# State-space outputs computed with the chunks as stationary operand and turned by TensorE; state-space inputs written to memory unnormalised during the feed-forward block

## The chip, the cores and the metric

The kernel runs on one core of one Trainium2 chip. The metric is the device time of one execution in microseconds (us). Float32 data is used throughout; the dense products split each operand into a high part (a 32-bit type that TensorE multiplies in one pass, `fp32r`) and a low part, and add three products.

## The reference

One inference step of a small decoder trunk with two layers, for 512 prompt tokens and 8 single-token samples (520 columns), width 1024. Every layer is "half feed-forward, mixer, half feed-forward". The change touches the first layer's mixer, a diagonal state-space model (S5), and what stands just before and after it:

```python
x = x + FFN_RES * swiglu(rmsnorm(x, ffn_norm[layer, 0]), ...)     # "ffn00" below
h = rmsnorm(x, mix_norm[layer])
# s5_mixer: 64 groups of 16 channels, 64 complex states per group
x_re, x_im = einsum('bngc,gpc->bngp', ug, bb_re), einsum(..., bb_im)
s_re, s_im = associative_scan(combine, (l_re, l_im, x_re, x_im))    # s[n] = lam*s[n-1] + x[n]
y = einsum('bngp,gcp->bngc', s_re, c_re) - einsum('bngp,gcp->bngc', s_im, c_im)
y = gelu(y + d * uf)
out = (y @ w_glu_v) * sigmoid(y @ w_glu_g)                          # "glu" below
```

## The kernel before, in words

Columns are tokens and partitions are channels: `x` is 128 partitions by 8 tiles by 520 columns. The instruction streams of the engines (TensorE, VectorE, ScalarE, GpSimd, and SyncE, which only issues DMAs) are written by hand and joined by semaphores, so the order within a stream is the order of the program, and an instruction that waits holds up all behind it.

The state-space layer works on chunks of L = 8 tokens: 64 chunks of 8. Its steps, in order:

1. `ffn00` ends with eight dense products ("down" products, tile d = 0 to 7), each followed by an update of `x[:, d]` on VectorE (L1876) and a square on ScalarE for the norm. Then come the sum of squares, a root on ScalarE (`std`, L994), a reciprocal on VectorE (L1557) and a spread of it over the partitions by TensorE (L2358). Beside these VectorE and TensorE prepare the tables of the state-space layer (`ctc`, the tap products), and DMAs on ScalarE's queue write and reread the table `wsh`.
2. Inputs. VectorE multiplies each tile of `x` by gain and norm and reorders its columns by step in the chunk (`u`, L1971). SyncE sends each tile to memory (`rows_out`) and brings it back with partitions (channel of the group, step) as `ush` (`rows_in`). GpSimd does the same for the 8 samples, which become 8 more columns of `ush` (L3322, L3324).
3. `chunk_inputs(t)`, t = 0 to 7 (L2717): weights `wsh` (64 columns) times `ush` (64 chunks and 8 samples) give each chunk's contribution to the state; ScalarE copies them out (L1239 to L1241).
4. `chunk_scan` on VectorE, in two halves of 16 pairs of groups: ten steps over the whole half (L674, L677, L678), then four blocks of four pairs (L696, L702, L705); each block raises `s_sc` by one, and one tile's states are then complete. `beside(step)` puts other VectorE work between the steps.
5. `sample()`: the outputs of the 8 samples (L2756), after GpSimd's sums over `sn` (L3331 to L3335).
6. `outputs(t)`, t = 0 to 7: weights `tsh` (128 columns, the taps) and `ctc` (128 columns, 64 partitions) stay in the array, and the 64 chunks of a group stream through (L2736, L2742). The result has partitions (step, channel). `gelu(t)` on ScalarE, then a DMA to memory on ScalarE's queue, and eight small DMAs back (four from SyncE in `gate_rows`, four from GpSimd, L3342), so that partitions are channels again; then `hi_out` (ScalarE, L1269) and `lo_out` (VectorE, L1995) split it into `xh` and `xl`.
7. The "glu" products: per tile d one of values and one of gates, each 8 tiles of depth by 6 matmuls of 260 columns (L2332). The first (d = 0, values) takes up its k-th depth tile when `xl_rdy` says that tile k of the outputs is split.

`ush` lies where the glu weights' buffers `wh`, `wl` lie, so their first weights can be split (`his` on ScalarE, `los` on VectorE) only when the outputs no longer need `ush`. `tsh` lies where `wsh` lies, so its loads (`tap_rows` on SyncE) wait for the chunk inputs. `keep_busy` is a product of 512 columns whose result nobody reads. A turn is a transpose of 128x128 on TensorE (L2345).

Of the kernel before, what the change touches and what calls it, by code (L numbers as in the profile page):

```python
# [112 lines left out]
SB_RMS, SB_TAPS, SB_STATE = 1, 2, 3  # L113
YS_BANK, TURN_BANK, FIN_BANK = 7, 6, 2
# [142 lines left out]
def yoco_step(nc, inp, out):  # L257
# [6 lines left out]
    with ctx:  # L264
# [19 lines left out]
        with ExitStack() as s:  # L284
            ush, = take(s, ("ush", [P, NG, XW], F32))
# [13 lines left out]
        with ExitStack() as s:  # L299
            bp, tmpc, lamc = take(s, ("bp", [P, KD, L, 2, NS], F32), ("tmpc", [P, 2, 2, KD * NS], F32),  # L300
                                  ("lamc", [P, 2, KD, NS], F32))
            with ExitStack() as a:
                xin, xsin, grow = take(a, ("xin", [P, 4, D], F32), ("xsin", [NB, D], F32),
                                       ("grow", [P, P], F32))
            with ExitStack() as a:
                h0, = take(a, ("h0", [P, 2 * HF, TOK], F32R))
            with ExitStack() as a:
                u, xs, sn, ct0 = take(
                    a, ("u", [P, KD, TOK], F32), ("xs", [P, 2, NPAIR, NBK, NB8 + 1], F32),
                    ("sn", [P, 2, NPAIR, NB], F32), ("ct0", [P, 2, KD, P], F32))  # L310
# [56 lines left out]
        xsm = tb[:, 0, 0:2 * NPAIR * NB].rearrange("p (r n b) -> p r n b", r=2, n=NPAIR)  # L367
# [24 lines left out]
        def plane(j):  # L392
# [3 lines left out]
        dr_u, dr_w, dr_y = (nc.dram_tensor(n, shape, F32).ap() for n, shape in (  # L396
            ("s5_u_rows", (KD, P // GC, GC, L, NCH)), ("s5_w_rows", (KD, P // GC, GC, L, 2 * NS)), ("s5_y_rows", (KD, L, GC, P // GC, NCH))))
# [3 lines left out]
        def y_ps(t):  # L401

            a = 2 * (t % 4)
            return ps[:, a:a + 2, 0:QP * NCH].rearrange("p h (q n) -> p h q n", q=QP)

        def yr(t):

            return (ta[:, t % 2, 0:SEQ], yr2[:, t % 2, :])[t // 2 % 2]
# [53 lines left out]
        now = {"hi": 8, "lo": 2, "used": 4, "up": 1, "xh": 8, "xl": 1, "xf": 1, "ev": 1, "ps": 1, "ph": 1, "hh": 1, "hl": 0, "sum": 11,  # L462
               "add": 8, "seed": 8, "p5": 3, "u2": 0, "sg": 8, "h": 8, "in": (IN_0, IN_0)}
# [195 lines left out]
        def chunk_scan(own, tt, tmp, lo, hi, done, beside=None):  # L659
# [6 lines left out]
            def block(m, b0, b1):  # L666

                return xs[:, :, lo:hi, 0, b0 + 1:b1 + 1] if m == NBK - 1 else xs[:, :, lo:hi, m + 1, b0:b1]
# [12 lines left out]
            for m in range(1, NBK):  # L681
                advance(block(m, 0, NB8), block(m - 1, 0, NB8), mu[:, 0], NB8)
# [3 lines left out]
            for s, coef in ((1, mu[:, NBK - 1]), (2, mu2[:, 0]), (4, mu2[:, 1])):  # L686
                advance(block(NBK - 1, s, NB8), block(NBK - 1, 0, NB8 - s), coef, NB8 - s)
# [28 lines left out]
        def _(sp):  # L716
# [75 lines left out]

            sp.wait_ge(w_used, at["glu"])
            for r, nm_ in enumerate(("re", "im")):
# [3 lines left out]

            def rows_out(t):

                sp.wait_ge(s_u, t + 1)
                sp.dma_start(dr_u[t].rearrange("g c i n -> (g c) (i n)"), u[:, t, 0:SEQ]).then_inc(r_out[t % 2], 16)

            def rows_in(t):

                sp.wait_ge(r_out[t % 2], R_0[t % 2] + 16 * (t // 2 + 1))
                if t >= 2:
                    sp.wait_ge(r_in[t % 2], 16 * (t // 2))
                sp.dma_start(ush[:, 8 * t:8 * t + 8, 0:NCH], dr_u[t].rearrange("g c i n -> (c i) g n")).then_inc(r_in[t % 2], 16)

            for t in range(KD):
                rows_out(t)
                if t >= 1:
                    rows_in(t - 1)
                if t == 3:
                    sp.wait_ge(s_kd, 1)
                    sp.dma_start(dr_k.rearrange("t g c e o -> (g c) t (e o)")[:, :, (L - 1) * GC:(2 * L - 1) * GC],
                                 ktc.rearrange("p t j c -> p t (j c)")).then_inc(r_tap, 16)
            rows_in(KD - 1)

            def tap_rows(half):

                sp.wait_ge(s_x, KD // 2 * (half + 1))
# [10 lines left out]
            def gate_rows(t):  # L834

                sp.wait_ge(r_out[t % 2], R_0[t % 2] + 16 * (KD // 2 + t // 2 + 1))
                sp.wait_ge(r_in[t % 2], 16 * (KD // 2 + L // 2 * (t // 2)))
                if t >= 4:
                    sp.wait_ge(xl_rdy, GEN["glu"] + t - 3)
                for j in range(L // 2):  # L840
                    sp.dma_start(yr(t)[:, NCH * j:NCH * j + NCH], dr_y[t, j].rearrange("c g n -> g c n")).then_inc(r_in[t % 2], 16)

            for t in range(KD - 1):
                gate_rows(t)
            load(b + 2, b % 2, gv[:, :, P:2 * P], KD)
            gate_rows(KD - 1)
# [100 lines left out]
        def _(act):  # L947
# [227 lines left out]
            def ffn_first():  # L1175
# [7 lines left out]
                for half in range(2):  # L1183
# [11 lines left out]
                    for d in range(KD):  # L1195
# [37 lines left out]
            def chunk_inputs(t):  # L1233

                act.wait_ge(s_x, t + 1)
                x_ps = ps[:, QP * (t % 2):QP * (t % 2) + QP, 0:2 * XW].rearrange("p q (r w) -> p r q w", r=2)
                for r in range(2):
                    x_b = x_ps[:, r, :, 0:NCH].rearrange("p q (b m) -> p q m b", m=NBK)
                    run(xs[:, r, QP * t:QP * t + QP, 1:NBK, 0:NB8], x_b[:, :, 0:NBK - 1, :], ACT.Copy)  # L1239
                    run(xs[:, r, QP * t:QP * t + QP, 0, 1:NB8 + 1], x_b[:, :, NBK - 1, :], ACT.Copy)  # L1240
                run(xsm[:, :, QP * t:QP * t + QP, :], x_ps[:, :, :, NCH:XW], ACT.Copy).then_inc(s_xe, 1)  # L1241

            act.wait_ge(rb_rdy, NORM["s5"])
            run(rbc[:, 0:SEQ].rearrange("p (i c) -> p c i", i=L), ps[:, 6, :].rearrange("p (c i) -> p c i", i=L), ACT.Copy)
            run(rbc[:, SEQ:TOK], ps[:, 7, 0:NB], ACT.Copy).then_inc(s_sb, 1)
            act.wait_ge(s_e, 3 + KD)
            run(ktc.rearrange("p t j c -> p (t j c)").rearrange("p (b m) -> p b m", b=2), ps[:, 0:2, :], ACT.Copy).then_inc(s_sb, 1)
            act.wait_ge(s_tr, 1)
            run(s0[:, :, :, :], ps[:, 5, :].rearrange("p (r b n) -> p r n b", r=2, b=NB), ACT.Copy).then_inc(s_sb, 1)
            for t in range(KD):  # L1250
                chunk_inputs(t)

            def gelu(t):

                act.wait_ge(s_yp, t + 1)
                if t == 0:
                    act.wait_ge(s_sn, 1)
                else:
                    act.wait_ge(r_out[t % 2], R_0[t % 2] + 16 * (KD // 2 + t // 2))
                run(tb[:, t % 2, 0:SEQ].rearrange("p (q h n) -> p h q n", q=QP, h=2), y_ps(t), ACT.Gelu_apprx_tanh).then_inc(xn_rdy, 1)  # L1260
                act.wait_ge(xn_rdy, XN["glu"] + t + 1)
                act.dma_start(dr_y[t].rearrange("j c g n -> (j c) (g n)"), tb[:, t % 2, 0:SEQ]).then_inc(r_out[t % 2], 16)

            def hi_out(t):
# [2119 lines left out]
```

## Time and profile before

| | before |
|---|---|
| median of 3 runs | 2057.05 us (2052.8 to 2058.31) |
| profiled execution, its own time | 2054.37 us |
| its span, first to last instruction | 2052.7 us |
| mean granted TensorE clock | 0.974 |
| TensorE busy | 1997.8 us, 97% of the span |
| VectorE, ScalarE, GpSimd busy | 1284.7, 810.6, 153.3 us |

The span is what the rows below are placed in: "433.29" is 433.29 us after the first instruction. The granted clock is a share of TensorE's full 2.4 GHz: 1.00 is that level, 0.50 is its other level, 1.2 GHz. A matmul's recorded duration contains the way through the array; how fast matmuls follow each other is read from a group's length divided by its count. One float32 matmul of the program is two instructions in these rows; a dense `fp32r` one and a turn are one. The end of the time is the end of TensorE's work on the last feed-forward block, so the state-space stage counts by when the dense products after it can run.

### The profile page before, as it was taken

Reading aid. Unit: us, or ns where it says so; the run is one execution under the profiler, and the core shown is the slowest. Engines: PE = TensorE matmul, PEld = TensorE weight load, DVE = VectorE, ACT = ScalarE, POOL = GpSimd, SP = SyncE. Lnnn points to the kernel's source line nnn. Section 1 sums busy time; section 2 is a strip of 40 time slices with the busy share of each in tenths; the row PEclk is TensorE's granted clock in tenths of the full one; section 3 lists DMA queues with packets and bytes.
Section 4 is the critical chain, followed back from the end, with each engine's and each line's share of the span. In section 5 each row is a group of like instructions: output and inputs, shape, how many; then the busy total and the mean of one; then the engine's idle time right before and its main releaser. Section 6 shows DMA issues by size and latency. Waiting matters only on the chain.

```text
span 2052.7 us, 41181 instructions
## 1 busy us (share of the span) xinstructions
PE 1997.8 (97%) x17318; PEld 1909.5 (93%) x17318; DVE 1284.7 (63%) x1797; ACT 810.6 (39%) x1255; POOL 153.3 (7%) x264
## 2 busy tenths in 40 slices
PE   8999999969999999999999999999999999999999
PEld 7999999958999999999999999998566799999998
DVE  5445476776348848566785775754774438657474
ACT  5222222221225525344452443544664335435252
POOL 3002002022100000000000000000036200000000
PEclk9999999975899999999999999999999999999999
DMA  6332234873342223331423232232146532322322
GB/s 148 88 97 85 81 92 117 241 155 89 109 154 83 83 83 124 99 97 53 134 95 121 86 111 77 82 105 57 42 130 169 172 103 83 124 83 91 116 73 73
DMA packets 266160, 215.75 MB, mean 105 GB/s; under 512 B 45572, under 2 KB 238626, under 8 KB 265986
## 3 DMA queue, kind: packets, MB, share of 16 engines
q1 hardware_dynamic: 253312, 190.15, 31.4%
q10 hardware_dynamic: 5970, 12.50, 1.9%
q0 software_dynamic: 6704, 10.63, 1.9%
q8 instruction: 128, 2.10, 0.4%
q14 instruction: 46, 0.38, 0.1%
HBM read 197.38 MB, written 12.43 MB: 102 GB/s over the span
## 4 chain that ended last, share of the span: by engine, by line
PE 90%; DVE 5%; ACT 3%; issue 2%; DMA 1%; SPq 0%; ACTq 0%; DVEq 0%; POOLq 0%
PE ps L2403 25%; PE ps L2332 25%; PE ps L2431 24%; PE ps L2345 3%; PE ps L2736 1%; PE ps L2742 1%; PE ps L2839 1%; PE ps L2945 1%; PE ps L2978 1%; PE ps L3101 1%; PE ps L3150 1%; PE ps L3115 1%; PE ps L2922 1%; DVE xl L1571 1%; DVE wl L1620 0%
## 5 line engine op out<-in xcount | busy, mean ns | idle before, releaser
L2332 PE MATMUL ps<-xh,wh 128*128 128x260 f32 x1120 | 296.2, 286 | 1.8 <-DVE xl L1571 1.4
L2332 PE MATMUL ps<-xl,wh 128*128 128x260 f32 x1120 | 292.2, 283 | 0.0
L2431 PE MATMUL ps<-xoh,wh 128*128 128x260 f32 x992 | 281.7, 284 | 1.3 <-DVE sq L1787 1.3
L2431 PE MATMUL ps<-xoh,wl 128*128 128x260 f32 x992 | 281.5, 284 | 0.0
L2431 PE MATMUL ps<-xol,wh 128*128 128x260 f32 x992 | 281.0, 283 | 0.0
L2403 PE MATMUL ps<-xh,wh 128*128 128x260 f32 x872 | 229.0, 284 | 0.7 <-DVE wl L1620 0.7
L2403 PE MATMUL ps<-xl,wh 128*128 128x260 f32 x872 | 227.1, 283 | 0.0
L2332 PE MATMUL ps<-xh,wl 128*128 128x260 f32 x1120 | 226.1, 284 | 0.0
L1041 ACT ACTIVATE wh<-rw 128x1024 fp32r<-128x1024 f32 (+1 forms) x135 | 138.8, 1029 | 218.6 <-PE ps L2403 151.7
L2332 PEld LDWEIGHTS ps<-xh,wh 128*128 128x128 f32 x1120 | 212.2, 189 | 6.7 <-issue 4.0
L964 ACT ACTIVATE wh<-raw 128x1024 fp32r<-128x1024 f32 (+1 forms) x90 | 100.5, 1116 | 285.3 <-PE ps L2332 267.8
L2332 PEld LDWEIGHTS ps<-xl,wh 128*128 128x128 f32 x1120 | 211.6, 189 | 0.4 <-issue 0.4
L1620 DVE TENSOR_TENSOR wl<-rw,wh 128x1024 fp32r<-128x1024 f32 (+1 forms) x135 | 160.4, 1188 | 67.3 <-ACT wh L1041 67.2
L2431 PE MATMUL ps<-xoh,third 128*128 128x260 f32 x1040 | 198.7, 284 | 0.6 <-DVE sq L1787 0.6
L2431 PEld LDWEIGHTS ps<-xoh,wh 128*128 128x128 f32 x992 | 186.9, 188 | 1.6 <-DVE wl L1620 1.6
L2431 PEld LDWEIGHTS ps<-xol,wh 128*128 128x128 f32 x992 | 187.2, 189 | 0.0
L2431 PEld LDWEIGHTS ps<-xoh,wl 128*128 128x128 f32 x992 | 187.1, 189 | 0.0
L2403 PE MATMUL ps<-xh,wl 128*128 128x260 f32 x872 | 175.7, 283 | 0.0
L1531 DVE TENSOR_TENSOR wl<-raw,wh 128x1024 fp32r<-128x1024 f32 (+1 forms) x92 | 120.6, 1311 | 86.0 <-ACT wh L964 78.3
L2332 PEld LDWEIGHTS ps<-xh,wl 128*128 128x128 f32 x1120 | 173.0, 189 | 0.0
L2403 PEld LDWEIGHTS ps<-xh,wh 128*128 128x128 f32 x872 | 164.6, 189 | 1.8 <-DVE wl L1620 1.2
L2431 PEld LDWEIGHTS ps<-xoh,third 128*128 128x128 f32 x1040 | 164.9, 188 | 0.8 <-DVE third L1620 0.8
(534 smaller groups left out, 4258.3 us busy)
## 6 DMA issues: line engine op xcount, KB each, us to landing
rw<-ffn_w_gate SPq DMA_DIRECT2D x33, 1024.0 KB, 5.4
rw<-ffn_w_up SPq DMA_DIRECT2D x33, 1024.0 KB, 8.3
rw<-ffn_w_down SPq DMA_DIRECT2D x12, 2048.0 KB, 8.1
raw<-ffn_w_gate SPq DMA_DIRECT2D x22, 512.0 KB, 3.8
raw<-ffn_w_up SPq DMA_DIRECT2D x22, 512.0 KB, 3.8
raw<-ffn_w_down SPq DMA_DIRECT2D x16, 704.0 KB, 4.9
rw<-ffn_w_down SPq DMA_DIRECT2D x6, 1536.0 KB, 6.7
cb<-cache_ckv SPq DMA_DIRECT2D x72, 128.0 KB, 3.9
```

Source lines behind the costliest of these rows:

```text
L964: run(wh[par_][:, 0:size], raw[par_][:, 0:size], ACT.Copy).then_inc(w_hi, 1)
L1041: run(as_slot(name, slot_h(name, n), n), raw_of(name, n), ACT.Copy).then_inc(z_hi, 1)
L1531: tt(wl[par_][:, 0:size], raw[par_][:, 0:size], wh[par_][:, 0:size], ALU.subtract).then_inc(w_lo, 1)
L1571: stt(xl[:, k, :], x[:, k, :], gain[:, g + k:g + k + 1], xh[:, k, :], ALU.mult, ALU.subtract).then_inc(xl_rdy, 1)
L1620: tt(as_slot(name, slot_l(name, n), n), raw_of(name, n), as_slot(name, slot_h(name, n), n), ALU.subtract).then_inc(z_lo, 1)
L2332: got = mm(ps[0:width, bank + half, 0:HALF], w[par_][:, k * width:k * width + width], src[:, k0 + k, half * HALF:half * HALF + HALF], star ...
L2345: return nc.tensor.transpose(dst, src, ident[0:rows, 0:rows])
L2403: got = mm(ps[:, bank + half, T0], w[:, cols], src_[:, k, half * HALF:half * HALF + HALF], start=first and m == 0 and s == 0, stop=last an ...
L2431: got = mm(ps[:, bank + mat, T0], w[:, cols], src[:, j, k, :], start=first and k == 0 and m == 0 and s == 0, stop=k == 3 and m == 1, skip_ ...
L2736: mm(ps[:, 2 * (t % 4) + h, q * NCH:q * NCH + NCH], tsh[:, g, :, :].rearrange("p j c -> p (j c)"), ush[:, g, 0:NCH], start=q == 0, stop=Fa ...
L2742: got = mm(ps[:, 2 * (t % 4) + h, q * NCH:q * NCH + NCH].rearrange("p (b m) -> p b m", m=NBK), ctc[rows, r, n, :, :].rearrange("p j c -> p ...
L2839: got = mm(ps[:, 2 * (i % 2) + half, 0:HALF], cols, src[:, k, half * HALF:half * HALF + HALF], start=k == 0 and o == 0 and s == 0, stop=k ...
```

## The change

Inputs: `x` times gain, without the norm, is reordered and sent to memory while `ffn00` still runs, by ScalarE for tiles 0 to 6 (`rows_out`, with the DMA on ScalarE's queue) and by VectorE and SyncE for tile 7. SyncE reads the tiles back when the last dense product of `ffn00` is done. VectorE then multiplies each tile of `ush` by the chunk's norm (`row_rstd`, made from the spread norm by a product and a reduction). The chunks now stand in the order in which the scan keeps them. The 8 samples get a tile `usm` of their own, with the last chunk as ninth column, and products of their own (`sample_inputs`, 9 columns). Their two DMAs move from GpSimd's queue to ScalarE's. The sums over `sn` stay on GpSimd, but start after the carried states were turned, which is now after the chunk inputs.

Outputs: `outputs(s)`, s = 0 to 3, does two tiles at once: the 64 chunks are the stationary operand (64 columns) and the 128 columns of `tsh` or `ctc` stream; tile e of the pair goes to partitions 64e and up. The result has chunks as partitions. `gelu(s)` (two instructions) reorders on the way out, `turned_rows(s)` turns eight blocks of 128x128 back on TensorE, and `hi_out`/`lo_out` split two tiles per instruction straight from PSUM. The way through memory is gone. The first glu product is cut up (`gate_values`), and 15 `keep_busy` products are put into TensorE's stream.

```diff
@@ ScalarE, in ffn00's second half, after the square of tile d
+                            if d < KD - 1:
+                                rows_out(d)
+            def rows_out(d):
+                if d >= 2:
+                    act.wait_ge(r_out[d % 2], R_0[d % 2] + 16 * (d // 2))
+                own(run(ta[:, d % 2, 0:SEQ].rearrange("p (i m b) -> p i m b", i=L, m=NBK),
+                        x[:, d, 0:SEQ].rearrange("p (b m i) -> p i m b", m=NBK, i=L), ACT.Copy,
+                        scale=gain[:, GAIN["s5"] + d:GAIN["s5"] + d + 1]))
+                act.dma_start(dr_u[d].rearrange("g c i n -> (g c) (i n)"), ta[:, d % 2, 0:SEQ]).then_inc(r_out[d % 2], 16)
@@ VectorE, after ffn00's last update (tile 7), then after the norm
+                            ts(ta[:, d % 2, 0:SEQ].rearrange("p (i m b) -> p i m b", i=L, m=NBK), x[:, d, 0:SEQ].rearrange("p (b m i) -> p i m b", m=NBK, i=L),
+                               gain[:, GAIN["s5"] + d:GAIN["s5"] + d + 1], None, ALU.mult).then_inc(s_us, 1)
...
-            for k in range(KD):
-                stt(u[:, k, 0:SEQ].rearrange("p (i c) -> p i c", i=L), x[:, k, 0:SEQ].rearrange("p (c i) -> p i c", i=L),
-                    gain[:, GAIN["s5"] + k:GAIN["s5"] + k + 1], rbc[:, 0:SEQ].rearrange("p (i c) -> p i c", i=L), ALU.mult, ALU.mult).then_inc(s_u, 1)
+            own(tt(by_own, ps[:, 6, :].rearrange("p (n i) -> p n i", i=L), own_step.unsqueeze(1).to_broadcast([P, NCH, L]), ALU.mult))
+            own(V.tensor_reduce(row_rstd.rearrange("p (m b) -> p b m", m=NBK), by_own.rearrange("p (b m) i -> p b m i", m=NBK), AX.X, ALU.add))
+            tt(us[:, :, :], us[:, :, :], ps[:, 7, 0:NB].unsqueeze(1).to_broadcast([P, KD, NB]), ALU.mult).then_inc(s_us, 1)
+            for t in range(KD):
+                dve.wait_ge(r_in[t % 4], RI_0[t % 4] + 16 * (t // 4 + 1))
+                tt(ush[:, place(t), :], ush[:, place(t), :], row_rstd.unsqueeze(1).to_broadcast([P, 8, NCH]), ALU.mult).then_inc(s_u, 1)
@@ ScalarE
             for t in range(KD):
                 chunk_inputs(t)
+                if t == 1:
+                    act.wait_ge(r_w, RW_0 + 32)
+                    act.wait_ge(s_ct, 1)
+                    act.dma_start(usm[L - 1:P:L, :, 0:NB], dr_us.rearrange("t g c b -> c (t g) b")).then_inc(r_w, 16)
+            def gelu(s):
+                act.wait_ge(s_yp, s + 1)
...
+                for h in range(2):
+                    run(rows[:, h], ps[:, y_bank(s) + h, :].rearrange("p (q j c) -> p q j c", q=QP, j=L), ACT.Gelu_apprx_tanh).then_inc(xn_rdy, 1)
+            def hi_out(s):
+                act.wait_ge(s_tp, s + 1)
+                run(pair_of(xh, s), pair_ps, ACT.Copy).then_inc(xh_rdy, 2)
@@ VectorE, beside the second half of the scan
             def first_tiles(step):
-                if step in (6, 9):
-                    lo_out((6, 9).index(step))
+                if step == 3:
+                    lo_out(0)
+                elif step == 7:
+                    lo_out(1)
+                elif step == 8:
+                    new_low(0)
+                    los(g0)
@@ TensorE
+            def outputs(s):
+                pe.wait_ge(s_sc, 2 * s + 2)
...
+                            mm(ps[NCH * e:NCH * e + NCH, bank + h, q * P:q * P + P], ush[:, place(t).start + n, :],
+                               tsh[:, 8 * t + n, :, :].rearrange("p j c -> p (j c)"), start=q == 0, stop=False, skip_group_check=True)
...
+                        for h, e in ((0, 0), (1, 1), (0, 1), (1, 0)):
+                            rows, n = slice(NS * h, NS * h + NS), QP * (2 * s + e) + q
+                            got = mm(ps[NCH * e:NCH * e + NCH, bank + h, q * P:q * P + P], xsr[rows, n, r, :, :].rearrange("p m b -> p (m b)"),
+                                     ctc[rows, r, n, :, :].rearrange("p j c -> p (j c)"), start=False, stop=r == 1, skip_group_check=True)
             for t in range(KD):
                 chunk_inputs(t)
+            carried_turns()
+            for t in range(KD):
+                sample_inputs(t)
+            pe.wait_ge(s_xe, KD)
+            for j in range(4):
+                keep_busy(TURNED_BANK + j % 2)
             sample()
-            for t in range(KD):
-                outputs(t)
+            for j in range(3):
+                keep_busy(TURNED_BANK + j % 2)
+            for s in range(2):
+                outputs(s)
+                turned_rows(s)
+            pe.wait_ge(w_lo, g0 + 1)
+            pe.wait_ge(s_q7, 1)
+            gate_values(0, KD // 2)
+            for j in range(8):
+                keep_busy(y_bank(1) + j % 2)
+            outputs(2)
+            turned_rows(2)
+            outputs(3)
+            pe.wait_ge(s_q7, 2)
+            gate_values(KD // 2, KD - 2)
+            turned_rows(3)
+            gate_values(KD - 2, KD).then_inc(w_used, 1)
```

The small remainder: SyncE's `tap_rows` wait for the sample inputs as well, the final states of the prompt are made by four small GpSimd instructions, and the DMAs of the samples' final states move from ScalarE's queue to SyncE's.

## Rows read from the trace of the kernel before

**Rows 1.** The page: each engine's busy time, share of the span, instructions.

```profile
PE 1997.8 (97%) x17318; PEld 1909.5 (93%) x17318; DVE 1284.7 (63%) x1797; ACT 810.6 (39%) x1255; POOL 153.3 (7%) x264
```

**Rows 2.** The chain that ended last, 395 to 545 us: start, length, what.

```profile
424.92 3.37 DMA s_new_rows<-u
428.58 4.51 DMA ush<-s_new_rows
...
524.61 2.11 DMA s_y_rows<-tb
...
528.61 2.90 DMA yr<-s_y_rows
...
532.95 12.11 PE ps L2332 x99
```

**Rows 3.** Windows of 2 us: length, busy PE, PEld, DVE, ACT, POOL, clock, DMA.

```profile
428.00:430.00 2.00, 0.00 (x0) 0.00 (x0) 2.00 (x3) 0.00 (x0) 1.36 (x2) 0.55 0.82 230
...
438.00:440.00 2.00, 1.97 (x55) 1.81 (x51) 0.00 (x0) 1.24 (x8) 0.00 (x0) 0.89 0.75 209
...
462.00:464.00 2.00, 2.00 (x12) 2.00 (x11) 1.90 (x7) 0.77 (x2) 0.00 (x0) 0.50 1.20 217
```

**Rows 4.** TensorE's timeline, 396 to 560 us: start, length, instructions, idle before.

```profile
423.98 0.65 PE L2345 MATMUL ps<-cst,sn 128*128 128x128 f32 x4
424.48 1.02 PE L2670 MATMUL ps<-x,cst 128*128 128x512 f32 x2
...
441.36 1.22 PE L2717 MATMUL ps<-ush,wsh 128*64 128x72 f32 x32 [1.40 <-DMA ush<-s_u_rows]
...
461.12 3.68 PE L2736 MATMUL ps<-ush,tsh 128*128 128x64 f32 x16 [3.92 <-DVE xs L705]
464.73 3.68 PE L2742 MATMUL ps<-xs,ctcw 64*128 64x64 f32 x32
...
524.09 3.43 PE L2670 MATMUL ps<-x,cst 128*128 128x512 f32 x4
...
533.53 0.40 PE L2332 MATMUL ps<-xh,wl 128*128 128x260 f32 x2
```

**Rows 5.** VectorE's timeline, 395 to 545 us.

```profile
417.29 0.70 DVE L1876 SCALAR_TENSOR_TENSOR x<-ps,x 128x520 f32<-128x520 f32 x1 [1.58 <-PE ps L2332]
...
420.38 0.97 DVE L1557 RECIPROCAL rstd<-sd 128x130 f32<-128x130 f32 x1 [0.56 <-ACT sd L994]
...
441.03 0.76 DVE L674 TENSOR_TENSOR stmp<-mu,xs 128x256 f32<-128x256 f32 x2 [7.36 <-ACT tb L1241]
...
453.03 1.63 DVE L674 TENSOR_TENSOR stmp<-mu,xs 128x224 f32<-128x224 f32 x2
...
468.56 0.76 DVE L674 TENSOR_TENSOR stmp<-mu,xs 128x256 f32<-128x256 f32 x2
...
484.69 0.69 DVE L1995 TENSOR_TENSOR xl<-ta,xh 128x512 fp32r<-128x512 f32 x1 [4.16 <-ACT xh L1269]
...
491.90 0.69 DVE L1995 TENSOR_TENSOR xl<-ta,xh 128x512 fp32r<-128x512 f32 x1 [2.39 <-ACT xh L1269]
...
519.11 1.22 DVE L1531 TENSOR_TENSOR wl<-raw,wh 128x1024 fp32r<-128x1024 f32 x1
```

**Rows 6.** ScalarE's timeline, 395 to 545 us.

```profile
395.99 1.38 ACT L964 ACTIVATE wh<-raw 128x1408 fp32r<-128x1408 f32 x1 [10.72 <-DMA raw<-ffn_w_down]
...
422.93 1.09 ACT L1244 ACTIVATE rbc<-ps 128x512 f32<-128x512 f32 x1 [2.59 <-PE ps L2358]
...
424.12 1.02 ACT L1247 ACTIVATE sq<-ps 128x1024 f32<-128x1024 f32 x1
...
468.45 0.60 ACT L1260 ACTIVATE tb<-ps 128x512 f32<-128x512 f32 x1 [5.67 <-PE ps L2742]
```

**Rows 7.** GpSimd's timeline, 395 to 545 us.

```profile
431.47 2.63 POOL L3331 TENSOR_TENSOR kpT<-lst,tb 128x256 f32<-128x256 f32 x2
...
452.69 1.42 POOL L3335 TENSOR_TENSOR sn<-sn,tb 128x512 f32<-128x512 f32 x1 [17.24 <-ACT tb L1241]
```

More of the change, by code:

```diff
@@ L832, in _ @@
             tap_rows(1)
[L834 to L844, printed above, removed]
+            sp.wait_ge(s_fe, 1)
+            for r in range(2):
+                for j in range(2):
+                    sp.dma_start(out[4 + r][0].rearrange("b (n h) p -> n b (h p)", h=2)[16 * j:16 * j + 16],
+                                 sn[:, :, :, :].rearrange("p r n b -> p (r n b)")[:, (2 * r + j) * P:(2 * r + j + 1) * P]).then_inc(s_fo, 16)
             load(b + 2, b % 2, gv[:, :, P:2 * P], KD)
-            gate_rows(KD - 1)
             load(b + 3, (b + 1) % 2, gg[:, :, P:2 * P], KD)
@@ new lines, in sample_inputs @@
+            def sample_inputs(t):
+                if t == 0:
+                    pe.wait_ge(s_ct, 2)
+                    pe.wait_ge(r_w, RW_0 + 48)
+                for q in range(QP):
+                    for r in range(2):
+                        for h in range(2):
+                            c = (QP * t + q) * (NB + 1)
+                            got = mm(ps[NS * h:NS * h + NS, r, c:c + NB + 1], wsh[:, 8 * t + 2 * q + h, r * NS:r * NS + NS],
+                                     usm[:, 8 * t + 2 * q + h, :], start=True, stop=True, skip_group_check=True)
+                got.then_inc(s_x, 1)
@@ new lines, in turned_rows, with gate_values @@
+            def turned_rows(s):
+                pe.wait_ge(xn_rdy, XN["glu"] + 2 * s + 2)
+                if s >= 1:
+                    pe.wait_ge(xl_rdy, GEN["glu"] + 2 * s)
+                for j in range(L):
+                    got = turn(ps[:, TURNED_BANK + j // 4, j % 4 * P:j % 4 * P + P], turned_y[s % 2][:, j * P:j * P + P])
+                got.then_inc(s_tp, 1)
+            def gate_values(k0, k1):
+                for k in range(k0, k1):
+                    pe.wait_ge(xl_rdy, GEN["glu"] + k + 1)
+                    for m, (w, srcs_) in enumerate(((wh, (xh, xl)), (wl, (xh,)))):
+                        for half in range(2):
+                            for src in srcs_:
+                                got = mm(ps[:, half, 0:HALF], w[g0 % 2][:, k * P:k * P + P], src[:, k, half * HALF:half * HALF + HALF],
+                                         start=k == 0 and m == 0 and src is xh, stop=k == KD - 1 and m == 1)
+                return got
@@ L2778, in _ @@
                     pe.wait_ge(s_fe, 2)
-                if d == 0:
-                    pe.wait_ge(xn_rdy, XN["glu"] + 5)
-                    keep_busy(0)
-                    keep_busy(1)
-                    pe.wait_ge(s_q7, 1)
-                product(g0 + 2 * d, g0 % 2, KD, X, 2 * (d % 2), ready=(xl_rdy, GEN["glu"]) if d == 0 else None)
-                if d == 0:
-                    pe.wait_ge(xn_rdy, XN["glu"] + KD)
+                if d >= 1:
+                    product(g0 + 2 * d, g0 % 2, KD, X, 2 * (d % 2))
                 if d == KD - 1:
```

288 lines of the change are left out of this document (136 added, 152 removed).

## The prediction

> **What bounds the kernel now.** I read the page first: TensorE is busy 97% of the span [rows 1], so a change pays by removing TensorE work, or time in which TensorE waits or runs slowly. Over the whole kernel that is little, but the windows from 416 to 546 us show that the state-space stage is where it lies. TensorE's windows there have three kinds: idle ones, ones with some work, and full ones at clock 0.50 [rows 3]. The stage runs from the last update of `ffn00` at 418.0 [rows 5] to the end of the first glu product at 533.9 [rows 4]; after that the dense products follow without gaps, 99 in 12.11 us, 0.122 each [rows 2]. So the question is when that product ends after the change.
>
> Next I read the chain that ended last. It goes through the samples' two trips to memory, 3.37 and 4.51 us [rows 2], then the chunk inputs, then VectorE's scan from 441.03; its first half ends at 468.56 [rows 5]. TensorE's outputs start at 461.12 [rows 4] and are full at half clock [rows 3]. VectorE waits inside the scan 4.16 and 2.39 us for rows back from memory [rows 5]. The tail is gelu, a write of 2.11 us, a read of 2.90, two splits, the last depth tile [rows 2].
>
> **The start of the scan.** The eight multiplications after the norm, the way out to memory and the samples' trip leave the path. VectorE now does, after 418.0: the strided product of tile 7 (estimate 1.1, as ScalarE's strided copy of that size took 1.09 [rows 6]), two sums of 512 columns (1.3; one took 0.69 [rows 5]) and three small instructions (0.9), so the reciprocal starts at 421.3, not 420.38 [rows 5]: 0.9 later. Before, 1.6 us lay between its end (421.35) and the first reading of the spread norm (422.93 [rows 6]). After: reciprocal to 422.3, spread to 423.9, then product, reduction and samples (0.7 + 0.7 + 0.3), to 425.6. Eight multiplications of 512 columns at 0.65 and one of the taps, 0.3: 431.1.
>
> The data is there by then: tiles 0 to 6 were written during `ffn00`; tile 7 leaves SyncE at about 419.5, and a write of 256 KB landed in 2.11 and reads in 2.9 to 4.51 [rows 2], so it is back by 428 and wanted at 430.5. On ScalarE `chunk_inputs(2)` and all behind it wait for the samples' first DMA, issued at about 426 and landed (3.37 at most [rows 2]) by 429.5; the fourth tile is out at 431.5. I take 431.5 for the scan's start instead of 441.03: 9.5 us gained, bounds 8 to 11.
>
> **The scan.** The first half took 27.5 us, 441.03 to 468.56; seven equal steps took 12.0 of it, until 453.03 [rows 5]. There one pair of products took 1.63 us, where one of more elements took 0.76 [rows 5], while GpSimd ran a sum of 1.42 that reads SBUF [rows 7]. Without this the half takes 26.6, and 26.3 with its slightly shorter last steps. But GpSimd's sums, which ran while VectorE multiplied the inputs, now fall into the scan: four of 256 elements (two took 2.63 [rows 7]) and two of 512, 8.1 us together. At the row's price, 0.9 of VectorE per 1.42, they cost 5.1; bounds 0 (the two engines miss each other) and 8.1. I take 5. The half ends at 431.5 + 26.3 + 5 = 462.8, 5.8 earlier than before.
> The row shows less than the whole GpSimd instruction lost. The Trainium skill, page "SBUF — State Buffer", section "Who interferes with whom", speaks against this move: a VectorE instruction with two SBUF inputs and a GpSimd instruction that reads SBUF exclude each other for the whole instruction. By it the cost would be up to 8.1 and the time 3 us longer.
>
> In the second half stand seven steps (12.0), `lo_out(0)` and `lo_out(1)` with 1024 columns (1.2 each, as the weights' split of 1024 took 1.22 [rows 5]), two shorter steps (1.5 and 1.4), the samples' low part (0.3) and `los(g0)` (1.2): 18.8, so 481.6. This holds if the rows are there when wanted, at 469.7 and 477.5. Two blocks are ready 5 us before the half's end, at 457.8.
>
> **The outputs.** The nearest row for chunks as weights is the chunk inputs: 64 weight columns in two halves of the array, 32 instructions with 72 columns in 1.22 us at full clock [rows 4], without the last one's way about 32 ns each. With 128 columns 57 ns. The taps part of `outputs(s)` has 32 instructions, 1.8 us. The states part has 64, on four quarters of the array: 3.6 if two run at a time, 1.8 if four; no row shows quarters. I take 2.7: 4.5 per `outputs(s)` at full clock, bounds 3.6 to 5.4, twice that at half. Before, one tile took 7.2 at half clock [rows 4], so two took 14.4.
>
> Which clock? Before, the outputs alternate 128 columns of weights with 64 streamed, and the clock stays at 0.50 [rows 3]. The chunk inputs, mostly streaming, began at half clock at 433.3 (4.51 after 428.58 [rows 2]) and brought it to full in the window from 438 [rows 3]. The new outputs are of the second kind, so I take full clock, but 2 us more for the first, which begins after a wait. `outputs(0)` ends at 464.3. Then two gelus, 1.5 (one took 0.60 [rows 6]); eight turns, 1.0 (four took 0.65 [rows 4]); a split of 1024 columns, 1.1 (1.02 [rows 6]): 467.9, before 469.7. `outputs(1)` from 466.8 leads to 474.9, before 477.5. No stall is left on VectorE, with 2 us to spare.
>
> **The tail.** TensorE then waits for `los(g0)` until 481.6, some 8 us, and the clock falls: it fell at about 428.5 after work ended at 425.5 [rows 3, 4]. From there, one after another on TensorE:
>
> - four depth tiles, 24 products: 2.9 at full clock, 5.8 at half; I take 4.9;
> - eight `keep_busy`: one took 1.02 with its way [rows 4], 0.86 in a row: 6.9;
> - `outputs(2)` 4.5, gelus 1.5, turns 1.0, `outputs(3)` 4.5 (the scan's blocks for them are ready at 487.6 and 492.6, before TensorE comes, at 493.4 and 500.4);
> - gelus, samples' high and low part: 2.1; two depth tiles 1.5; turns 1.0; split high and low 2.5; two depth tiles 1.5.
>
> Sum 31.9, end at 513.5. The next product's weights are split behind `hi_out(3)` and `lo_out(3)`, under the last two depth tiles, with 0.2 us to spare; without this cover at most 1.2 more. The gain is 533.9 - 513.5 = 20.4.
>
> **What I cost at nothing.** Seven copies of 1.1 us and seven DMA issues on ScalarE during `ffn00`: ScalarE idles there, 10.72 us at one place [rows 6]. The taps' loads now wait for the sample inputs; I expect the first half by 455, wanted at 457.8. The removed 64 small DMAs free SyncE and GpSimd, which nothing waits for. The final states' four GpSimd instructions and the DMAs moved to SyncE end before the tail does. Glu's later products are unchanged.
>
> **The sum.** Own time 2054.37 - 20.4 = 2034.0; this execution stands 2.7 below the median, so 2057.05 - 20.4 = 2036.6 by the median, rounded to 2036.5. With the bounds of scan start, GpSimd, outputs, clock in the first depth tiles and gelus (2 more if the reordered writes cost 1.09 each) all to one side it is 2026 to 2045.
>
> **Rivals.**
> - *The first two outputs run at half clock* (9.0 each, turns 1.8). Rows come at 471.2, 1.5 late, and the second at 483.5, 4.5 late; VectorE stalls 6 us as it did before. 2042.5. For it: the wait before `outputs(0)`, and sample inputs with 64 weight columns to 9 streamed. Chance 0.10. [...]
> - *All four run at half clock*, the depth tiles behind them too: 13.9 more, 2056.5, no change. For it: the old outputs never left 0.50 [rows 3]. Against it: the streaming share. 0.10.
> - *Quarters of the array exclude each other*: 64 instructions at 113 ns, 7.2. Each outputs 9.0; 9 more in the tail and 4.5 of stall: 2050. 0.08.
> - *`ffn00`'s last weights come late.* ScalarE's longest wait there is for just such a DMA [rows 6], and seven writes of 256 KB now share the engines, some behind a 4 MB table on ScalarE's queue. At most some 5 us: 2041.5. 0.04.
> - *The other side: the clock never rises in the stage.* Place: the fifteen `keep_busy`, all outputs, all depth tiles. At half clock `keep_busy` costs 1.7 (two took 3.43 [rows 4]), so the eight cost 6.9 more and the first depth tiles 0.9: 7.8 on top of 2056.5, so 2064. It decides from the point where the tail takes over 52 us instead of 32. Before, two `keep_busy` and the dense products brought the clock up; that speaks against it. 0.06.
>
> **Chances and range.** My forecast has 0.62. A difference under 0.3%, 6.2 us, can hardly be told from none here. Faster by more: forecast, first, fourth and half of the third rival, 0.80; within: the rest of the third and the second, 0.14; slower: 0.06. The range goes from the forecast's low bound, 2026, to 2051 and takes in all but the second and last rivals, 0.16.
>
> **What would show it.** Right: scan start near 431.5; pairs of products over 1.2 us only where GpSimd runs; `outputs` of 4 to 6.5 us at clock 1.00; idle TensorE before the first depth tile; eight `keep_busy` of 0.86; first glu product ended near 513. Wrong: windows at 0.50 between 495 and 510, VectorE idle before `lo_out`, or TensorE idle before 417.

## The result and the profile after

| | before, same chip | after |
|---|---|---|
| median of 4 runs | 2055.6 us (2052.8 to 2058.31) | 2038.22 us (2035.3 to 2040.26) |
| ratio, 95% interval | | 0.9914, 0.9895 to 0.9934 |
| profiled execution, own time and span | 2054.37 and 2052.7 us | 2040.26 and 2038.6 us |
| mean granted clock | 0.974 | 0.988 |

The change makes the kernel 17.4 us faster by the medians, where 20.4 were forecast; the median came out 1.7 us above the forecast one. By the two profiled executions the spans differ by 14.1 us; this one of after is the slowest of its four, that of before stands 1.2 us below its median here.

The page's line of busy times answers to [rows 1]:

```profile
PE 1984.0 (97%) x17632; PEld 1886.6 (93%) x17632; DVE 1285.1 (63%) x1798; ACT 815.5 (40%) x1234; POOL 134.6 (7%) x238
```

TensorE has more instructions and is busy 13.8 us less: what went is time at half clock, as the mean granted clock says. VectorE's work is the same, so I look for the gain in where it waits. Its timeline (start, length, what; idle time before it and what ended that in brackets) answers to [rows 5]:

```profile
422.14 0.70 DVE L1880 SCALAR_TENSOR_TENSOR x<-ps,x 128x520 f32<-128x520 f32 x1 [1.58 <-PE ps L2349]
422.95 2.08 DVE L1891 TENSOR_SCALAR ta<-x,gain 128x512 f32<-128x512 f32 x1
424.96 1.10 DVE L1962 TENSOR_TENSOR ctcw<-tmpc 128x512 f32<-128x512 f32 x1
...
428.18 0.95 DVE L1561 RECIPROCAL rstd<-sd 128x130 f32<-128x130 f32 x1
...
439.12 0.76 DVE L685 TENSOR_TENSOR stmp<-mu,xsr 128x256 f32<-128x256 f32 x2 [1.29 <-ACT xsr L1250]
...
444.27 1.20 DVE L685 TENSOR_TENSOR stmp<-mu,xsr 128x256 f32<-128x256 f32 x2
...
447.04 2.14 DVE L685 TENSOR_TENSOR stmp<-mu,xsr 128x256 f32<-128x256 f32 x2
...
454.88 1.44 DVE L685 TENSOR_TENSOR stmp<-rstc,xsr 128x160 f32<-128x160 f32 x2
...
468.46 0.76 DVE L685 TENSOR_TENSOR stmp<-mu,xsr 128x256 f32<-128x256 f32 x2
...
475.38 1.23 DVE L2007 TENSOR_TENSOR xl<-ps,xh 128x1024 fp32r<-128x1024 f32 x1
...
483.02 1.23 DVE L2007 TENSOR_TENSOR xl<-ps,xh 128x1024 fp32r<-128x1024 f32 x1
...
485.57 1.22 DVE L1535 TENSOR_TENSOR wl<-raw,wh 128x1024 fp32r<-128x1024 f32 x1
```

The last update of `ffn00` begins at 422.14, 4.85 us later than before: something that was costed at nothing was not. The scan begins at 439.12, only 1.9 us earlier than before. In its second half the two low parts (475.38 and 483.02) have no bracket: the stalls of 4.16 and 2.39 us [rows 5] are gone. TensorE's timeline shows the rest, and answers to [rows 4]:

```profile
463.82 1.97 PE L2771 MATMUL ps<-tsh,ush 128*64 128x128 f32 x32
465.72 0.76 PE L2777 MATMUL ps<-ctcw,xsr 64*64 64x128 f32 x17
467.43 1.54 PE L2777 MATMUL ps<-ctcw,xsr 64*64 64x128 f32 x47 [0.95 <-issue]
...
486.85 0.58 PE L2797 MATMUL ps<-xh,wh 128*128 128x260 f32 x1 [8.96 <-DVE wl L1535]
...
492.18 7.03 PE L2687 MATMUL ps<-x,cst 128*128 128x512 f32 x16
499.14 1.97 PE L2771 MATMUL ps<-tsh,ush 128*64 128x128 f32 x32
501.04 1.98 PE L2777 MATMUL ps<-ctcw,xsr 64*64 64x128 f32 x64
...
517.87 0.64 PE L2797 MATMUL ps<-xh,wl 128*128 128x260 f32 x2
```

The first glu product ends at 518.5 (517.87 + 0.64) where it ended at 533.9. `outputs(2)` takes 3.9 us for two tiles, from 499.14 to 503.02, where one took 7.2. `outputs(0)` takes 5.2 and `outputs(1)` 4.3, with gaps of 0.95 and 0.23 us for which the profile names no releaser. The windows of 2 us (length, busy PE, PEld, DVE, ACT, POOL, clock, DMA) give the clock and answer to [rows 3]:

```profile
462.00:464.00 2.00, 2.00 (x9) 0.75 (x9) 1.90 (x7) 1.51 (x2) 0.00 (x0) 1.00 1.20 177
...
486.00:488.00 2.00, 1.15 (x5) 1.16 (x6) 1.90 (x6) 0.00 (x0) 0.00 (x0) 0.50 0.06 15
...
500.00:502.00 2.00, 2.00 (x58) 1.83 (x56) 0.00 (x0) 0.00 (x0) 0.00 (x0) 1.00 0.04 8
516.00:518.00 2.00, 2.00 (x11) 2.00 (x11) 0.82 (x1) 0.00 (x0) 0.00 (x0) 0.50 0.02 7
```

In the windows from 462 and 500 the outputs run at full clock. It is low at 486, after 9 us of idle TensorE, and again at 516, behind the short products and waits of the tail.

What made the update late stands in ScalarE's timeline ("ACTq" is ScalarE issuing a DMA):

```profile
375.57 1.38 ACT L964 ACTIVATE wh<-raw 128x1408 fp32r<-128x1408 f32 x1 [6.38 <-DMA raw<-ffn_w_down]
...
375.63 0.81 ACTq L1206 DMA_DIRECT2D wsh<-s_w_rows  x1
...
378.68 13.42 ACTq L1220 DMA_DIRECT2D s_u_rows<-ta  x1
392.21 1.38 ACT L964 ACTIVATE wh<-raw 128x1408 fp32r<-128x1408 f32 x1 [13.55 <-PE ps L2349]
```

The issue of one tile's rows took 13.42 us, right behind the issue of the 4 MB load of `wsh` on the same queue. ScalarE did nothing else meanwhile, and split its next weights at 392.21. TensorE ran out of weights meanwhile:

```profile
394.16 0.43 PE L2368 MATMUL ps<-sq,ones 128*32 128x130 f32 x8 [2.70 <-ACT sq L989]
```

Another 0.80 us of idle time follows at 395.38, and the clock is 0.64 and 0.51 in the windows from 396 and 398. Before, TensorE waits for nothing between 355 and 417. Idle TensorE before 417 was one of the prediction's signs of being wrong.

### The profile page after: what moved, and what is told of

Read it like the earlier page. It is cut to its first block, busy times and chain, and to the rows that moved or that the text cites. A ratio compares the mean times of both kernels' runs of the same rounds, so it can differ in the third digit from the quotient of the medians.

```text
span 2038.6 us, 41705 instructions
## 1 busy us (share of the span) xinstructions
PE 1984.0 (97%) x17632; PEld 1886.6 (93%) x17632; DVE 1285.1 (63%) x1798; ACT 815.5 (40%) x1234; POOL 134.6 (7%) x238
## 4 chain that ended last, share of the span: by engine, by line
PE 84%; DVE 6%; ACT 3%; issue 3%; SPq 2%; DMA 1%; ACTq 1%; DVEq 0%
PE ps L2420 25%; PE ps L2448 24%; PE ps L2349 24%; PE ps L2362 2%; SPq L642 1%; PE ps L2908 1%; PE ps L3014 1%; PE ps L3047 1%; PE ps L3170 1%; SPq L627 1%; DVE stmp L685 1%; DMA raw<-ffn_w_down 1%; ACTq L1220 1%; PE ps L2991 1%; DVE xl L1575 1%
```

## The experiments

All times stand beside runs of the kernel before on the same chip; the median of those was 2053.15 us for the first four, 2054.37 for the next three, 2052.94 for the last two. A useful second number is the time from that weight split (375.57 in after) to the last update's start (422.14): 46.57 us in after, 42.41 before. ScalarE's splits before, and the one ahead of it in after:

```profile
358.48 1.38 ACT L964 ACTIVATE wh<-raw 128x1408 fp32r<-128x1408 f32 x1 [5.28 <-PE ps L2332]
...
374.88 1.38 ACT L964 ACTIVATE wh<-raw 128x1408 fp32r<-128x1408 f32 x1 [6.57 <-PE ps L2332]
```

```profile
358.20 1.38 ACT L964 ACTIVATE wh<-raw 128x1408 fp32r<-128x1408 f32 x1 [5.27 <-PE ps L2349]
```

That number begins at a split which itself moves: 16.40 us behind the one ahead of it before, 17.37 in after, where it waits for its weights' DMA and not for TensorE. Counted from the split ahead of it, the way to the last update takes 63.94 us in after and 58.81 before: 5.1 more.

By the whole time only experiment 6 stands clear of the interval of after (0.9895 to 0.9934). What the other edits do is read in the stage, from one profile of each.

**1. The rows' writes issued by GpSimd.**

```diff
 def rows_out(d):
...
-    own(run(ta[:, d % 2, 0:SEQ]..., x[:, d, 0:SEQ]..., ACT.Copy, scale=...))
-    act.dma_start(dr_u[d]..., ta[:, d % 2, 0:SEQ]).then_inc(r_out[d % 2], 16)
+    run(ta[:, d % 2, 0:SEQ]..., x[:, d, 0:SEQ]..., ACT.Copy, scale=...).then_inc(r_cp, 1)
...
+for d in range(KD - 1):                      # GpSimd
+    pool.wait_ge(r_cp, d + 1)
+    pool.dma_start(dr_u[d]..., ta[:, d % 2, 0:SEQ]).then_inc(r_po[d % 2], 16)
```

> The changed kernel whole, but the writes of the unnormalised rows of tiles 0 to 6 are issued by GpSimd on its own queue as soon as ScalarE's copy is done; ScalarE issues none of them. Theory (ScalarE is held inside the issue of tile 2's rows, 13.42 us, because that issue stands behind the 4 MB load of the input matrix on ScalarE's queue, and so splits its next weights late): with no issue to hold it, the feed-forward block's last update begins at about 417.3 us again, as in the kernel before, and not at 422.1; everything behind moves by 4 to 5 us, and the time is about 2033.5 us. Rival (the seven writes and their reads crowd the weight loads on the DMA engines, whoever issues them): the last update stays at 421 to 422 us and the time at about 2038. A second rival: a write issued by GpSimd lands so late that ScalarE waits for the buffer instead; then the idle time before a copy of a tile is several us and the last update is late all the same.

Measured: 2034.18 us (2028.08 to 2035.56), ratio 0.990, 0.9872 to 0.9927. ScalarE's and VectorE's timelines:

```profile
374.50 1.38 ACT L966 ACTIVATE wh<-raw 128x1408 fp32r<-128x1408 f32 x1 [6.75 <-DMA raw<-ffn_w_down]
...
381.64 1.38 ACT L966 ACTIVATE wh<-raw 128x1408 fp32r<-128x1408 f32 x1 [4.07 <-PE ps L2351]
```

```profile
416.37 0.70 DVE L1882 SCALAR_TENSOR_TENSOR x<-ps,x 128x520 f32<-128x520 f32 x1 [0.40 <-PE ps L2351]
```

The next split comes 7 us after the first, not 17, and the last update 41.87 us after it. The second rival falls, as no copy waited for its buffer. The first falls as the cause of the 4.85 us, as the same seven writes of 256 KB went out in the same stretch. Something of it is left: from the split at 356.76 to the last update it takes 59.61 us, 0.80 more than before, and TensorE waits 0.76 at 399.62 for weights whose load landed late. (The edit also lets SyncE's reads, from 416.29, wait for the load of `wsh`, which landed at 396.)

**2. Without the eight `keep_busy` ahead of `outputs(2)`.**

```diff
 gate_values(0, KD // 2)
-for j in range(8):
-    keep_busy(y_bank(1) + j % 2)
 outputs(2)
```

> The changed kernel without the eight busy-keeping products between the first half of the gate's products and outputs(2) (7.03 us of TensorE at half clock, from 492.18 us). Theory (they stand on the path and bring no clock that outputs(2) would not have soon): outputs(2) begins when its blocks of the scan are ready, at 492.5 to 493 us instead of 499.1, and the gate's last product ends about 6 us earlier, at about 512 us; the time is about 2032.5 us. Rival (without them the clock stays at its lower level): outputs(2) and outputs(3) take 6 to 7 us each instead of 3.9, the turns 2 us, and the last product ends at 517 to 520 us, so that the time is 2037 to 2040.

Measured: 2031.49 us (2030.97 to 2036.18), ratio 0.9901, 0.9876 to 0.9925. TensorE's timeline:

```profile
490.79 1.97 PE L2771 MATMUL ps<-tsh,ush 128*64 128x128 f32 x32 [0.39 <-DVE xsr L717]
...
509.73 0.64 PE L2797 MATMUL ps<-xh,wl 128*128 128x260 f32 x2
```

`outputs(2)` waits only for the scan (the releaser is VectorE's L717) and runs as fast as with the eight. The clock had risen with only the four depth tiles ahead of it at work: it is 0.50 in the window from 488, and 0.95 in the next:

```profile
490.00:492.00 2.00, 1.61 (x25) 1.37 (x25) 1.90 (x8) 0.00 (x0) 0.00 (x0) 0.95 0.00 0
```

In after it is 0.97 in the window from 492 and 1.00 behind it, so the eight ran at full clock and not, as the expectation says, at half. From the scan's start, which lay 1.9 us earlier here, to the first glu product's end it takes 73.2 us (437.19 to 510.37), and 79.4 in after (439.12 to 518.51): 6.2 us were spent on keeping the clock up, and were not needed for it.

**3. Without all fifteen.** The four and three ahead of `outputs(0)` go as well.

```diff
 pe.wait_ge(s_xe, KD)
-for j in range(4):
-    keep_busy(TURNED_BANK + j % 2)
 sample()
-for j in range(3):
-    keep_busy(TURNED_BANK + j % 2)
```

> As the kernel without the eight, and without the four and the three busy-keeping products ahead of outputs(0) as well (8.5 us of TensorE while it waits for the scan). Theory (these seven stand in idle time and hold the clock up for outputs(0) and outputs(1)): outputs(0) runs at the lower clock from 463.8 us, 7 us instead of 5.2, its turns 2 instead of 1.1, and VectorE waits 1 to 4 us for the first low parts, at 475.4 us; the time is 1 to 4 us above that of the kernel without the eight. Rival (the sample's products and outputs(0) raise the clock by themselves): outputs(0) and the scan's second half as before, and the time that of the kernel without the eight within 1 us.

Measured: 2031.78 us (2031.37 to 2034.65), ratio 0.9899, 0.9877 to 0.9922. TensorE's timeline and two windows:

```profile
460.04 3.56 PE L2771 MATMUL ps<-tsh,ush 128*64 128x128 f32 x32 [3.89 <-DVE xsr L717]
```

```profile
460.00:462.00 2.00, 1.97 (x18) 1.97 (x20) 1.92 (x7) 0.26 (x1) 0.00 (x0) 0.50 1.20 175
...
464.00:466.00 2.00, 1.51 (x56) 1.26 (x48) 1.90 (x6) 0.34 (x1) 0.00 (x0) 1.00 1.21 180
```

My theory was half right and of no consequence. The first half of `outputs(0)` does run at 0.50 (3.56 us instead of 1.97), but in the window from 464 the clock is 1.00, with only these products in between. The first low part comes 36.26 us after the scan's start (436.03 to 472.29), exactly as in after (439.12 to 475.38), so VectorE waits for nothing. The seven cost nothing either, since they stand in idle time.

**4. The rows sent only after the block.**

```diff
 square(SQ["ffn00"] + d, ...)
-if d < KD - 1:
-    rows_out(d)
 std(SQ["ffn00"] + KD, D, 5)
+for d in range(KD):
+    rows_out(d)
...
-ts(ta[:, d % 2, 0:SEQ]..., x[:, d, 0:SEQ]..., gain[...], None, ALU.mult).then_inc(s_us, 1)   # VectorE, tile 7
```

> The changed kernel with the copies and writes of all eight unnormalised tiles moved behind the feed-forward block: ScalarE makes them after the standard deviation, tile 7 too, so that VectorE has no product of tile 7. The block is undisturbed (last update at about 417.3 us) and nothing is sent ahead. Theory (what was sent early was paid for by the held ScalarE, and the gain of the change lies in the outputs alone): eight copies and issues of 2 to 2.3 us from 420.5 us, the first half's four tiles in the rearranged buffer by 434 and multiplied by 435, scan start at 437 to 440 us against 439.1, and the time 2036 to 2039. Rival (sending ahead is worth what was forecast for it, 9.5 us less the 4.85 that the block lost): scan start at 443 to 446 us, and the time 2042 to 2045.

Measured: 2043.71 us (2041.11 to 2047.04), ratio 0.9947, 0.9929 to 0.9965. VectorE's and ScalarE's timelines:

```profile
418.09 0.70 DVE L1878 SCALAR_TENSOR_TENSOR x<-ps,x 128x520 f32<-128x520 f32 x1 [1.59 <-PE ps L2343]
...
444.58 0.76 DVE L685 TENSOR_TENSOR stmp<-mu,xsr 128x256 f32<-128x256 f32 x2 [1.04 <-ACT xsr L1248]
```

```profile
434.83 1.20 ACT L1215 ACTIVATE ta<-x,gain 128x512 f32<-128x512 f32 x1 [1.12 <-DMA s_u_rows<-ta]
```

The rival holds: the block keeps its 42.41 us, but the scan begins 26.5 us after the last update, 9.5 later than in after (16.98). Its five times lie above all those of experiments 1 to 3 on that chip. What holds the scan here is ScalarE: its eight copies share two buffers and wait for the writes to land, as at 434.83. The chunk inputs start 19.6 us after the last update (12.1 in after), and their first 128 instructions take 6.06 us instead of 4.03. Sending ahead is worth 9.5 us against this arrangement, and 6.8 against the kernel before, whose scan began 23.74 after the last update; in the change as made the held ScalarE takes 4 to 5 of it back. From the scan's start on nothing differs: 79.3 us to the end of the first glu product (523.90), 79.4 in after. Before it was 92.9 (441.03 to 533.93), so what the change does from the scan's start on is worth 13.5 us, its longer first half included, whatever the rows do.

**5. GpSimd's sums taken out.**

```diff
-for i, dst in enumerate((sn[:, :, :, :], half)):
-    for r in range(2):
-        last = T(dst[:, r], lst[:, 0, 2 * i + r, :]..., s0[:, i, :, :], ALU.mult)
-own(last)
-own(T(sn[:, :, :, :], sn[:, :, :, :], half, ALU.add))
 pool.wait_ge(s_xe, KD + 1)
```

> The changed kernel without GpSimd's products and sum of the carried states (they run while VectorE is in the first half of the scan); left out is the carried state's part of the sample's outputs and states. Theory (what stretches the first half is GpSimd at work on SBUF beside it): the half's 29.34 us fall to about 26.0, every product of one form then taking what it takes in the second half (0.76 for two, 0.42 for one). Rival (the half is long for another reason, reads of its own fresh buffers or the DMAs of the tap rows beside it): it stays at 29 us or falls by less than 1.

The kernel leaves out the carried state's part of the sample's outputs and states. GpSimd's timeline in after shows what runs beside VectorE's long rows at 444.27, 447.04 and 454.88:

```profile
444.34 1.61 POOL L3401 TENSOR_TENSOR sn<-lst,tb 128x256 f32<-128x256 f32 x2 [5.73 <-ACT tb L1263]
445.92 1.58 POOL L3401 TENSOR_TENSOR kpT<-lst,tb 128x256 f32<-128x256 f32 x2
447.57 1.33 POOL L3403 TENSOR_TENSOR sn<-sn,kpT 128x512 f32<-128x512 f32 x1
...
454.65 1.25 POOL L3405 TENSOR_TENSOR sn<-sn,xsm 128x512 f32<-128x512 f32 x1 [5.75 <-ACT xsm L1265]
```

Measured: a first half of 27.9 us (436.77 to 464.68), so neither 26.0 nor 29; its one run took 2038.35 us. All rows up to the last sum are back at 0.76 and 0.42. The rest has two places in VectorE's timeline of this kernel:

```profile
452.44 2.18 DVE L708 TENSOR_TENSOR stmp<-mu,xsr 128x196 f32<-128x196 f32 x4
...
459.57 0.22 DVE L1995 TENSOR_TENSOR rbc<-rbc,ps 128x64 f32<-128x64 f32 x1 [0.93 <-PE ps L2810]
```

The last sum, which I had left in, still falls on it (2.18 where the next such group takes 1.18), and VectorE, now faster, waits 0.93 for the samples' product. Without these two 26.0 is left. So GpSimd's work beside VectorE costs 3.3 us in after: 2.4 in the 4.5 us of the first sums, 0.9 in the last's 1.25. The Trainium skill, page "SBUF — State Buffer", section "Who interferes with whom", has such a pair exclude each other for a whole instruction; the trace agrees that they slow each other, but VectorE lost 0.57 of GpSimd's time, not all of it.

**6. Both edits that paid** (experiments 1 and 2 together).

> The changed kernel with the two edits that shortened it when made alone: GpSimd issues the writes of the unnormalised rows, and the eight busy-keeping products are gone. Theory (they lie in different stretches of one chain): the gains add, 4 and 6.7 us, so that the time is about 2027.5 us and the gate's last product ends at about 505 us. Rival (one takes the other's cover away, the tap rows or the second half's weights being late next): 2030 to 2032 us.

Measured: 2026.92 us (2024.45 to 2030.01), ratio 0.987, 0.9852 to 0.9889. The gains add, as nearly as such times can tell. This beats both kernels: it lies 27 us under before, where after lay 17 under it.

**7. Tile 7 by ScalarE, the carried states loaded later.**

```diff
+rows_out(KD - 1)                             # ScalarE
 std(SQ["ffn00"] + KD, D, 5)
...
 for t in range(3, KD - 1):                   # SyncE
     rows_in(t)
+rows_in(KD - 1)
 for r, nm_ in enumerate(("re", "im")):
     for j in range(2):
         sp.dma_start(s0r[:, 2 * r + j, :], ...).then_inc(s_s0, 16)
-rows_in(KD - 1)
```

> As the kernel with both edits, and with tile 7's product made by ScalarE ahead of the standard deviation instead of by VectorE, and tile 7's read issued ahead of the loads of the carried states on SyncE's queue. Theory (VectorE's 2.0 us product and its two slow sums hold the reciprocal up by 2.9 us, and tile 7's read stands 3.4 us behind those loads): the reciprocal begins 1.5 us after the last update's end plus the square, table load, copy and standard deviation (3.6 us), so 1.6 us earlier; tile 7 is in its place when the other seven are multiplied; the scan begins about 15 us after the last update began instead of 16.9, and the time is about 2025.5 us. Rival (the path is the rows' way through memory, not VectorE): the scan begins 16.5 to 17.5 us after the last update as before, and the time is 2027 to 2028.

Measured: 2028.41 us (2023.63 to 2030.92), ratio 0.9875, 0.9853 to 0.9897: not told apart from experiment 6. In the profile the reciprocal starts 4.25 us after the last update's start, not 6; yet the scan starts 14.98 after it, against 15.64 in experiment 6 (417.73 to 433.37). The theory's place for the start was right, the saving against the kernel it is to be compared with was 0.7. VectorE's work is done early and it waits 1.64 us; the chain of waits says for what:

```profile
424.46 4.62 DMA s_new_rows<-us
...
429.10 0.61 ACTq L1261
```

**8. The 4 MB load issued by GpSimd, the rows again by ScalarE.**

```diff
-    act.dma_start(wsh[:, :, :], dr_w...).then_inc(r_wsh, 16)
...
+pool.wait_ge(r_w, RW_0 + 16)
+pool.wait_ge(x_upd, UPD["ffn00"] + 2)
+pool.dma_start(wsh[:, :, :], dr_w...).then_inc(r_wsh, 16)
```

> The changed kernel whole, ScalarE still issuing the writes of the rows; only the 4 MB load of the input matrix is issued by GpSimd on its own queue, after the same update of the block's second half. Theory (the issue of tile 2's rows holds ScalarE because it stands behind that load on the same queue): every issue of the rows takes 0.3 to 0.5 us, and from the weight split that stands beside tile 1's copy (374.5 to 376.3 us in all runs so far) to the last update it takes 41.5 to 42 us, as where GpSimd issued the writes, and not 44.3 to 46.6; the time is 2034 to 2035. Rival (the rows' writes are held by the traffic of the load itself, whichever queue it is on): an issue of 10 us or more stays, and so does the late last update; about 2038.

Measured: 2030.59 us (2029.44 to 2036.56), ratio 0.9882, 0.9864 to 0.99. ScalarE's timeline:

```profile
378.39 0.37 ACTq L1217 DMA_DIRECT2D s_u_rows<-ta  x1
```

The same issue of the same rows, on the same queue, takes 0.37 us, and the last update comes 41.61 us after the split, and 58.80 after the one ahead of it, as before. The load was under way beside it (issued at 371.66, landed 22.6 us later), so its traffic alone does not hold the issue. It was the load ahead of it on its queue that made it 13.42; by what means a queue holds its engine no run shows. The time does not test the expected 2034 to 2035: the four executions lie on both sides of it, from 2029.44 to 2036.56.

**9. As 7, with one read issued later.**

```diff
     chunk_inputs(t)
-    if t == 1:
+    if t == 3:
         act.wait_ge(r_w, RW_0 + 32)
```

> As the kernel with all four edits (GpSimd's writes, no eight, tile 7 by ScalarE, the states loaded later), and with ScalarE's read of the new rows, which waits for their write to land, issued after tile 3's copies instead of after tile 1's. Theory (in the kernel with four edits the scan's start hangs on that wait, which keeps ScalarE from tile 2's copy for 1.8 us): the scan begins 13.5 to 14 us after the last update instead of 14.98, and the time is 1 us less, 2025.5 to 2027. Rival (tile 3's products and copies are late for another reason): 14.5 to 15 us, and the time as before, 2027 to 2028.5.

Measured: 2029.9 us (2028.69 to 2032.87), ratio 0.9882, 0.9865 to 0.9898. The scan starts 13.94 us after the last update (418.47 to 432.41), as the theory has it, so ScalarE's wait for that write was what held it. The time doesn't show it. What follows the first glu product took 1518.8 us before, 1520.1 in after and 1519 to 1522 in the other profiles, but 1526 in this one; why is open. Such differences between executions are larger than the microsecond in question.

## Why the prediction was right, and where its steps were not

The time fell in the range and near the forecast. The first glu product ended at 518.5, 5.0 us behind the forecast 513.5, and nearly all of that is the late last update. From the start of that update to the end of the product 96.2 us were forecast and 96.4 measured. That they agree so closely is luck, as the errors of the steps cancel:

| step | forecast | measured |
|---|---|---|
| last update's start, against before | 0 | +4.85 |
| to the reciprocal | 4.0 | 6.0 |
| reciprocal to scan's start | 10.2 | 10.9 |
| scan's first half | 31.3 | 29.3 |
| second half, to the end of `los(g0)` | 18.8 | 18.3 |
| tail | 31.9 | 31.7 |

- **"What I cost at nothing" failed.** ScalarE's idle time was there, as the rows said, and the copies fit into it (1.24 to 1.27 each). The issues did not: one held ScalarE 13.42 us. Counted from the split at 358.20, this cost 5.1 us against before, and 2.7 to 4.1 in the three other profiles with the same arrangement (experiments 2, 3 and 5). With the load on another queue it cost nothing (experiment 8), with the writes on another 0.3 to 0.9 (experiments 1, 6, 7 and 9). The last weights did come late, as the fourth rival said, but for the most part through the issuing engine. Through engines shared by the transfers, as I had it there, came at most the 0.3 to 0.9 that is left where GpSimd issues the writes.
- **The start of the scan** was mis-sized at two places. Tile 7's product took 2.08 us, not 1.1, and the sums 1.10 and 1.09, not 0.65; the sums took 0.68 in experiment 4, where GpSimd's copies did not run beside them. That and slower reductions is 2.0 us. And I had left TensorE's own order out. Its part of the chain in after:

```profile
429.18 1.28 PE ps L2375 x10
...
432.35 1.94 PE ps L2687 x2
434.29 4.03 PE ps L2729 x128
```

  Behind the spread (L2375) come the rest of the tap products and a `keep_busy` of 1.94 us at half clock, and only then the chunk inputs, although VectorE has the first tile ready at 432.8. So the rows' trip, which I checked, was not the limit here; in experiment 6 the chain does go through it (3.96 us of `ush<-s_u_rows`).
- **The scan's first half**: the price by the row held (0.57 of GpSimd's time, 0.63 by the row), but the sums took 5.8 us and not 8.1, so 3.3 instead of 5.
- **The outputs**: full clock, as argued, and no stall left. `outputs(2)` and `outputs(3)` take 3.9 us and not 4.5: 64 instructions on quarters of the array in 1.98, so 31 ns each, and four run at a time. The three rivals at half clock and the one with excluding quarters fall.
- **The tail** came out at its sum: `outputs(2)` and `outputs(3)` were 1.2 us shorter together, and the last two depth tiles 1.3 longer, at half clock (515.74 to 518.51). That the eight `keep_busy` stood in it as a plain cost of 6.9 was right; that the outputs behind them need them was taken over unexamined from the program, and was wrong (experiment 2).
- **The rest**: 1.3 us were lost behind the stage in the profiled execution; the executions differ by that much and more.

## What to carry to other kernels

Count a DMA's issue as work of the engine that issues it, and look at what stands ahead of it on its queue: behind a large transfer it can hold the engine for many microseconds, and an engine with idle time is no cover for what comes after the issue in its order. A move that saves a trip is then better issued from a queue without large loads. Filler work that is to keep a clock up should be tried without: here the clock rose with the real products alone, those ahead of the filler's place in experiment 2 and those behind it in experiment 3. On the path the filler cost 6.2 us and saved none.

## What the runs showed of the hardware

- ScalarE's issue of a 256 KB write took 0.33 to 0.39 us, and 12.53 to 13.42 us right behind the issue of a 4 MB load on the same queue, in all four profiles with that order; with the load issued by GpSimd (which took 2.76 us to issue it) it was 0.33 to 0.37. GpSimd issued the same writes in 0.54 to 0.57, beside the load on ScalarE's queue too.
- Float32 products on quarters of the array (64 rows by 64 columns of weights, 128 columns streamed) follow each other every 31 ns at full clock when neighbours use different quarters; on halves (128 by 64) every 60 ns.
- In experiment 3 the granted clock is 0.50 in the window from 460 and 1.00 in that from 464, and TensorE ran only such products in between.
- VectorE took 2.0 to 2.1 us for a scaled copy of 512 columns in a new order, ScalarE 1.24 to 1.27 for the same form. Whether GpSimd's work beside it had a part in that was not tried.
